# A hybrid decoder layer: first merge in another order, scans copied by VectorE, square roots one SwiGLU group later

**Profiler page.** The page is one execution under the profiler, slowest core; times in us unless marked ns, Lnnn a source line. Parts: engine busy times, 40 slices in busy tenths (PEclk is TensorE's granted clock), DMA queues, the critical chain, the costliest instruction groups (busy, mean ns, idle before and its releaser), DMA issues.

```text
span 1228.8 us, 18327 instructions; the slowest of 8 cores (1211.2 to 1228.8 us)
## 1 busy us (share of the span) xinstructions
PE 1021.5 (83%) x5824; PEld 481.4 (39%) x5824; DVE 646.5 (53%) x959; ACT 509.7 (41%) x735; POOL 172.9 (14%) x301
## 2 busy tenths in 40 slices
PE   2635677996767989899989998999989999899994
PEld 1232233542323443346434443446434444454441
...
DMA  9994999799946754776985746936434457354321
GB/s 217 205 199 93 146 170 202 198 151 231 172 83 140 217 186 138 206 194 152 218 204 154 206 113 152 308 97 206 139 103 120 146 189 257 133 177 151 106 95 69
DMA packets 85421, 204.07 MB, mean 166 GB/s; under 512 B 33168, under 2 KB 36304, under 8 KB 85328
## 3 DMA queue, kind: packets, MB, share of 16 engines
...
...
## 4 chain that ended last, share of the span: by engine, by line
PE 55%; DVE 13%; issue 11%; ACT 9%; DMA 6%; SPq 3%; POOL 2%; DVEq 0%; ACTq 0%; POOLq 0%
PE ps L804 28%; PE ps L979 5%; PE ps L952 5%; PE ps L1009 4%; DMA u_rows<-w 3%; PE ps L964 3%; PE ps L989 3%; DVE lcx L1353 2%; SPq L667 2%; PE ps L811 2%; DMA slot<-w_bf 1%; PE ps L999 1%; ACT hm L1020 1%; POOL A L766 1%; ACT L1111 1%
## 5 line engine op out<-in xcount | busy, mean ns | idle before, releaser
L804 PE MATMUL ps<-h,slot 128*128 128x512 bf16 x1216 | 279.1, 389 | 18.8 <-ACT ftmp L1020 17.9
L804 PE MATMUL ps<-hm,slot 128*128 128x512 bf16 x896 | 224.9, 403 | 22.3 <-DMA slot<-w_bf 9.5
L804 PEld LDWEIGHTS ps<-h,slot 128*128 128x128 bf16 x1216 | 119.8, 100 | 170.5 <-issue 37.4
L1484 DVE TENSOR_TENSOR hid<-ftmp,ps 128x512 bf16<-128x512 f32 x88 | 59.2, 684 | 190.9 <-ACT ftmp L1020 130.2
L804 PEld LDWEIGHTS ps<-hm,slot 128*128 128x128 bf16 x896 | 89.3, 102 | 141.0 <-issue 52.6
L1020 ACT ACTIVATE ftmp<-ps 128x512 f32<-128x512 f32 x88 | 51.3, 597 | 92.3 <-PE ps L804 58.6
L979 PE MATMUL ps<-slot,hid 128*128 128x512 bf16 x384 | 87.5, 384 | 2.1 <-DVE hid L1484 2.1
L1020 ACT ACTIVATE hid<-ps,hcol 128x512 f32<-128x512 f32 x58 | 39.2, 685 | 114.9 <-PE ps L804 114.9
L1353 DVE SCALAR_TENSOR_TENSOR lcx<-a2r,colp_sb,lcx 128x512 f32<-128x512 bf16 (+1 forms) x96 | 74.2, 773 | 10.3
L720 POOL TENSOR_SCALAR rcol<-stat 128x1 f32<-128x1 f32 x80 | 20.8, 260 | 399.5 <-ACT hid L1144 148.7
L715 POOL DMA_DIRECT2D slot<-wall x64 | 35.8, 562 | 273.1 <-PE ps L804 203.4
...
## 6 DMA issues: line engine op xcount, KB each, us to landing
slot<-w_bf SPq DMA_DIRECT2D x185, 512.0 KB, 5.4
slot<-wall POOLq DMA_DIRECT2D x63, 512.0 KB, 12.0
w_bf<-slot SPq DMA_DIRECT2D x52, 512.0 KB, 10.4
x_res<-x SPq DMA_DIRECT2D x16, 512.0 KB, 9.8
out<-x_res SPq DMA_DIRECT2D x16, 512.0 KB, 3.4
w_bf<-wall POOLq DMA_DIRECT2D x11, 512.0 KB, 17.9
stmp<-x SPq DMA_DIRECT2D x10, 512.0 KB, 7.0
gB<-gains SPq DMA_DIRECT2D x8, 512.0 KB, 7.3
```

What stands on the lines that cost most here:

```text
L804: mm = e.matmul(bank, lhsT=w[:, c0 + k * step:c0 + k * step + 128], rhs=rhs(k), start=(k == 0), stop=(k == kt - 1))
L1484: e.tensor_tensor(out=blk(hid, i), in0=F(i % 2), in1=bank_of(("fu", b, i)), op=ALU.mult).then_inc(drained_by(("fu", b, i)), 1)
```

**Timings so far.**

| what | us |
|---|---|
| median of 3 runs (lowest, highest) | 1226.46 (1225.63, 1227.74) |
| time of the profiled execution | 1230.47 |
| span of its slowest core (core 6), all cores | 1228.8 (1211.2 to 1228.8) |
| busy: PE, DVE, ACT, POOL | 1021.5 (83%), 646.5 (53%), 509.7 (41%), 172.9 (14%) |
| weight loads of TensorE | 481.4 |
| granted TensorE clock, mean of core 6 | 0.932 of full speed |

**Computes.**

```python
h = rms_norm(x, g_mix)
z = h @ w_in + b_in                       # 3584 columns: u_a 512, u_b 1024, gates 2 x 1024
y_a = s5_mixer(u_a, ...)                  # scan; z = gelu(y); z * sigmoid(z @ w_glu + b_glu)
y_b = rglru_mixer(u_b, ...)
merged = gate_a * (y_a @ w_a_out) + gate_b * (y_b @ w_b_out)
x = x + merged @ w_o
h2 = rms_norm(x, g_ffn)
x = x + (silu(h2 @ w_ffn_gate) * (h2 @ w_ffn_up)) @ w_ffn_down      # 2816 hidden
x = x + sigmoid(rms_norm(x, g_ple_gate) @ w_ple_gate + b_ple_gate) * rms_norm(p @ w_ple, g_ple)
return rms_norm(x, g_final)

# rglru_mixer, per head of 64 channels
r, ig = sigmoid(xh @ w_r + b_r), sigmoid(xh @ w_i + b_i)
log_a = -8 * r * softplus(-lru_lambda)
a, mult = exp(log_a), sqrt(-expm1(2 * log_a))
h[t] = a[t] * h[t-1] + mult[t] * ig[t] * xh[t]
```

**Patch.** It has three parts.

First, the start. The gate-b products (`h0`) move up between the gate-a products and behind k6. In the last list the S5 branch's GLU (`glm`, `gle`) comes first, then the last two gate products, then the S5 output products (new kind `pa0`), and only then the RG-LRU's, which take VectorE's sum with them (`mg0`, as the S5 ones did before). The loads of block 1's first two x tiles move from behind the first gate product to behind the start list, `xq`, `xs`, `xt` of block 1 move into the merge, and `ua`, `bi` one or two slots up. k6 builds its table in gC and gD instead of h2, and the x loads therefore wait for that.

Second, the copies of the scans into A3. VectorE makes them itself from block 1 on, behind its scans (24 copies of 128 x 512); POOL keeps the 8 of block 0. The semaphore has a new name, `a3_done`.

Third, the two square roots of `lg` are a step `lq` of their own on ScalarE. In the SwiGLU slots it comes one group behind `lg`, at the start behind it at once.

```diff
-                    ("lt", 0), ("lt", 1), ("lg", 0), ("k4", 0), ("k5", 0), ("sxm", 0), ("le", 0), ("lc", 2), ("lc", 3), ("ri", 2), ("ri", 3), ("k5", 1), ("sxa", 0), ("sxb", 0), ("ub", 4), ("ub", 5),
-                    ("lg", 1), ("lt", 2), ("lt", 3), ("sxc", 0), ("sxd", 0), ("lc", 4), ("lc", 5), ("sxm", 1), ("g0", 0), ("g0", 1), ("sxa", 1), ("sxb", 1), ("le", 1), ("g0", 2), ("g0", 3), ("ri", 4),
-                    ("ri", 5), ("sxc", 1), ("sxd", 1), ("ub", 6), ("ub", 7), ("lg", 2), ("lt", 4), ("lt", 5), ("lc", 6), ("lc", 7), ("g0", 4), ("g0", 5), ("k6", 0), ("sym", 0), ("le", 2), ("g0", 6),
-                    ("ri", 6), ("ri", 7), ("sya", 0), ("sya", 1), ("h0", 0), ("h0", 1), ("syb", 0), ("syb", 1), ("zt", 0), ("k6", 1), ("sym", 1), ("lg", 3), ("lt", 6), ("lt", 7), ("sya", 2), ("sya", 3),
-                    ("syb", 2), ("syb", 3), ("g0", 7), ("h0", 2), ("zt", 1), ("h0", 3), ("h0", 4), ("le", 3), ("h0", 5), ("h0", 6), ("h0", 7)):
+                    ("lt", 0), ("lt", 1), ("lg", 0), ("lq", 0), ("k4", 0), ("k5", 0), ("sxm", 0), ("le", 0), ("lc", 2), ("lc", 3), ("ri", 2), ("ri", 3), ("ub", 4), ("ub", 5), ("lg", 1), ("lq", 1), ("k5", 1), ("sxa", 0),
+                    ("sxb", 0), ("lt", 2), ("lt", 3), ("sxc", 0), ("sxd", 0), ("lc", 4), ("lc", 5), ("sxm", 1), ("g0", 0), ("g0", 1), ("sxa", 1), ("sxb", 1), ("le", 1), ("g0", 2), ("g0", 3), ("ri", 4),
+                    ("ri", 5), ("h0", 0), ("h0", 1), ("ub", 6), ("ub", 7), ("lg", 2), ("lq", 2), ("sxc", 1), ("sxd", 1), ("lt", 4), ("lt", 5), ("lc", 6), ("lc", 7), ("g0", 4), ("g0", 5), ("h0", 2), ("h0", 3),
+                    ("k6", 0), ("sym", 0), ("le", 2), ("g0", 6), ("ri", 6), ("ri", 7), ("lg", 3), ("lq", 3), ("sya", 0), ("sya", 1), ("syb", 0), ("syb", 1), ("zt", 0), ("h0", 4), ("h0", 5), ("k6", 1), ("sym", 1),
+                    ("lt", 6), ("lt", 7), ("le", 3), ("sya", 2), ("sya", 3), ("syb", 2), ("syb", 3), ("g0", 7), ("zt", 1)):
...
-        if (kind, i) == ("g0", 0):
-            add("xl", 1, 0)
-            add("xl", 1, 1)
-    for kind, b, i in (("xl", 1, 2), ("xl", 1, 3), ("pb0", 0, 0), ("pb0", 0, 1), ("xq", 1, 0), ("pb0", 0, 2), ("xq", 1, 1), ("xs", 1, 0), ("pb0", 0, 3), ("pb0", 0, 4), ("xs", 1, 1), ("pb0", 0, 5),
-                       ("xt", 1, 0), ("pb0", 0, 6), ("pb0", 0, 7), ("glm", 0, 0), ("gle", 0, 0), ("gle", 0, 1), ("xt", 1, 1), ("glm", 0, 1), ("gle", 0, 2), ("gle", 0, 3)):
+    for kind, b, i in (("xl", 1, 0), ("xl", 1, 1), ("glm", 0, 0), ("gle", 0, 0), ("gle", 0, 1), ("glm", 0, 1), ("gle", 0, 2), ("gle", 0, 3), ("h0", 0, 6), ("h0", 0, 7), ("xq", 1, 0), ("xq", 1, 1), ("xl", 1, 2), ("xl", 1, 3),
+                       ("pa0", 0, 0), ("pa0", 0, 1), ("pa0", 0, 2), ("xs", 1, 0), ("pa0", 0, 3), ("pa0", 0, 4), ("xs", 1, 1), ("pa0", 0, 5), ("xt", 1, 0), ("pa0", 0, 6), ("pa0", 0, 7), ("xt", 1, 1)):
...
-                     ("F5", (("ri", 1), ("lt", 0), ("lt", 1), ("lg", 0), ("lc", 2), ("ub", 3))), ("F6", (("lc", 3),)), ("F7", (("le", 0),)), ("F8", (("ub", 4), ("ri", 2))),
...
+                     ("F5", (("ri", 1), ("lt", 0), ("lt", 1), ("lg", 0), ("lc", 2), ("ub", 3))), ("F6", (("lq", 0), ("lc", 3),)), ("F7", (("le", 0),)), ("F8", (("ub", 4), ("ri", 2))),
...
-                elif kind == "le":
-                    v0 = 8 * (4 * b + i)
-                    if i == 0 and b > 0:
-                        e.wait_ge(*fill_of(("pb", b - 1, 7)))
+                elif kind == "le" and b == 0:
+                    v0 = 8 * i
...
-                        e.tensor_copy(out=blk(A3, m), in_=lru_buf(b, m, 2)).then_inc(a3_p, 1)
+                        e.tensor_copy(out=blk(A3, m), in_=lru_buf(b, m, 2)).then_inc(a3_done, 1)
...
-                    for k, m in enumerate(tiles):
+                elif kind == "lq":
+                    v0 = 8 * (4 * b + i)
+                    for k, m in enumerate((2 * i, 2 * i + 1)):
                         e.wait_ge(lru_a, v0 + 3 + k)
                         e.activation(out=lru_buf(b, m, 2), in_=lru_buf(b, m, 2), func=AF.Sqrt).then_inc(lru_a, 1)
...
-                    p3, p4 = h2_f[:, 0:1024], h2_f[:, 1024:2048]
+                    p3, p4 = gC[:], gD[:]
...
+                    if b > 0 and i == 0:
+                        e.wait_ge(*fill_of(("pb", b - 1, 7)))
+                    if b > 0:
+                        for m in tiles:
+                            e.tensor_copy(out=blk(A3, m), in_=lru_buf(b, m, 2)).then_inc(a3_done, 1)
```

More of the change, by code:

```diff
@@ L279, in slab_table @@
             add((kind, b, i // 2), (E_UA if kind == "ua" else E_UB) + i // 2, 2048, (kind, b, i + 1))
-        elif kind in ("mg", "g0", "h0", "pb0", "mg0"):
+        elif kind in ("mg", "g0", "h0", "pa0", "mg0"):
             if kind in ("mg", "g0") and i % 2 == 0:
                 add(("ga", b, i // 2), E_GA + i // 2, 2048, ("ga", b, i + 1))
-            if kind in ("mg", "mg0") and i % 4 == 0:
+            if kind in ("mg", "pa0") and i % 4 == 0:
                 add(("pa", b, i // 4), E_PA + i // 4, 2048, ("pa", b, i + 3))
@@ L286, in slab_table @@
                 add(("gb", b, i // 2), E_GB + i // 2, 2048, ("gb", b, i + 1))
-            if kind in ("mg", "pb0") and i % 2 == 0:
+            if kind in ("mg", "mg0") and i % 2 == 0:
                 add(("pb", b, i // 2), E_PB + i // 2, 2048, ("pb", b, i + 1))
@@ L321, in uses_of @@
         return [("ga", b, i // 2)]
-    if kind == "pb0":
-        return [("pb", b, i // 2)]
+    if kind == "pa0":
+        return [("pa", b, i // 4)]
     if kind == "h0":
@@ L645, in sp @@
                 elif kind == "xl":
-                    if b == 1 and i >= 2:
+                    if b == 1 and i < 2:
+                        e.wait_ge(set_v, SET_V["out"])
+                    elif b == 1:
                         e.wait_ge(gout_a, 4)
+                        e.wait_ge(xq_a, 4 + i - 1)
                     elif i >= 2:
@@ L927, in pe @@
                     dense(("gb", b, i), slab(("gb", b, i // 2)), (i % 2) * 1024, 128, 8, lambda k: blk(hm[b % 2], k))
-                elif kind == "mg0":
+                elif kind == "pa0":
                     if i == 0:
@@ L1091, in act @@
                     if i % 2 == 0:
-                        e.wait_ge(a3_p, 2 * pair)
+                        e.wait_ge(a3_done, 2 * pair)
                         e.wait_ge(lru_v, 8 * pair)
@@ L1125, in act @@
                 elif kind == "h0":
-                    if i == 2:
-                        e.wait_ge(set_v, SET_V["out"])
+                    if i in (0, 6):
+                        e.wait_ge(set_v, SET_V["out" if i else "E"])
                     evict(("gb", b, i), gate1(i), bank_of(("gb", b, i)), AF.Tanh, bias=hc(C_BIN + 20 + i), scale=0.5)
@@ L1440, in dve @@
                                            in1=blk(A4, i).rearrange("q (s c) -> q c s", c=NCH), op0=ALU.add, op1=ALU.mult).then_inc(glu_v, 1)
-                elif kind == "pb0":
+                elif kind == "pa0":
+                    t = gate0(i)
+                    e.wait_ge(*drain_of(("ga", b, i)))
+                    e.wait_ge(*fill_of(("pa", b, i)))
+                    e.scalar_tensor_tensor(out=t, in0=t, scalar=1.0, in1=bank_of(("pa", b, i)), op0=ALU.add, op1=ALU.mult).then_inc(drained_by(("pa", b, i)), 1)
+                elif kind == "mg0":
                     t = gate1(i)
@@ L1445, in dve @@
                     e.scalar_tensor_tensor(out=t, in0=t, scalar=1.0, in1=bank_of(("pb", b, i)), op0=ALU.add, op1=ALU.mult).then_inc(drained_by(("pb", b, i)), 1)
[L1446 to L1450 removed]
+                    e.wait_ge(*drain_of(("pa", b, i)))
                     e.wait_ge(*drain_of(("pb", b, i)))
[L1452 removed]
                     if i > 0:
                         e.wait_ge(mrg_v, i)
[L1455 removed]
+                    e.tensor_tensor(out=blk(hid, i), in0=t, in1=gate0(i), op=ALU.add).then_inc(mrg_v, 1)
                 elif kind == "mg":
```

27 lines of the change are left out of this document (10 added, 17 removed), and 16 rows, old and new, of the table at.

**Outcome.** The kernel now needs 2.5% less time.

The changed kernel takes 1194.97 us (median of 4, 1193.61 to 1197.56) against 1226.05 for the kernel before (median of 4, 1225.21 to 1227.74). The ratio is 0.9747, interval 0.9727 to 0.9768: 31 us faster. The profiled execution took 1195.50 us, 35.0 less than that of the kernel before (1230.47). In some executions the cores of one die run at a lower granted clock and take longer; ratios use the other executions, and stages come from cores that are not slowed (cores 0 to 3 in e2_copies, the cores of 0.94 and more in e9_again to e12_both_moves).

What follows compares the result with a forecast made beforehand. It took PE and DMA both to be near their limit in the first block. Terms 12.5 - 3 + 19.4 + 5.6 = 34.5 us, less 2.5, gave 32 us off: 1194.5 us at the median, range 1182 to 1211.

Steps and rivals of the forecast that it cites:

- Part 1: First merge: gate products moved up and S5 products ahead of the RG-LRU's save 12.5 us, 1.5 of it clock.
- The anchor: First merge: the second transposition back of z stays at 172 us within 3 us.
- what is left behind it: First merge, from z's second transposition to the output projection: 34.0 us of work in the new order, 11 us less.
- The 1.5 us of clock: Block 0's output projection: the shorter wait ahead wins back 1.5 us on 32 matmuls that took 9.91 instead of 7.0.
- Part 2: Behind the first merge: weights and write-backs, with little DMA spare, take 3 us back, bounds 0 to 8.
- a sign of being wrong: Before 340 us: PE waits of over 2 us for slabs would show that too little was taken back for weights.
- Parts 3 and 4: Block 0's SwiGLU: square roots one group later and scan copies on VectorE save 19.4 us, bounds 10 and 24.
- One step: SwiGLU stages: each of the 12 pairs gets one more table load of 1.28 us, 15.4 us of ScalarE in all.
- Blocks 1 and 2: Their SwiGLU: Silu 2.5 us sooner, the next 0.7 late, clock 1; 2.8 us saved in each, 5.6 in all.
- the 2.5 us set aside: Whole kernel, no place given: 2.5 us off the gain for copies and new waits of under a microsecond.
- Weights: Rival, chance 0.14: weights become the pace of block 0, gain 15.6 us, time 1211.
- The rival on switches: Rival, chance 0.05: extra table switches show at all 12 pairs, 15.4 us on the path, gain 16.6, time 1210.

Runs made afterwards that it cites:

- e2_copies: The kernel before with only the scan copies moved from POOL to VectorE from block 1 on; ratio 0.9990 to the kernel before.
- e9_again: The changed kernel, unchanged, run again as a neighbour on the same chip; ratio 0.9784 (0.9655 to 0.9914) to the kernel before.
- e12_both_moves: The changed kernel with the S5 state's rounding ahead of the third pair's scans and block 1's S5 input products one group later; SwiGLU 0 took 141.5 us.
- e5_start_roots: The changed kernel with the scans copied by POOL in all blocks; ratio 0.9838 to the kernel before.
- e3_roots: The kernel before with only the square roots one group later in the SwiGLU; ratio 0.9943 to the kernel before.
- e4: The kernel before with copies on VectorE and square roots later, the start as before; ratio 0.9897 to the kernel before.
- e1_start: The changed kernel with POOL's copies and the square roots directly behind the exponentials, so only the start's new order; ratio 0.9910 to the kernel before.
- e10_no_root_switch: The changed kernel with Relu in place of Sqrt in blocks 1 to 3, so values differ; ratio 0.9815 (0.9693 to 0.9938) to the kernel before.
- e7_switch: The changed kernel with one more ScalarE table switch per SwiGLU pair, an Exp behind the roots; ratio 0.9841 to the kernel before.

**Why the prediction was right, and where it was not.**

The total, 1194.5 forecast and 1194.97 measured, is closer than its terms are, and that is luck. By the prediction's own steps:

- **Part 1, forecast 12.5.** Measured 6.3 until the output projection starts and 1.4 in it, 7.7. The projection was to start near 206 and starts at 210.65. The anchor held (second transposition of z at 172.84, forecast 172 within 3). The mis-sized term is "what is left behind it": 34.0 us forecast, 37.8 measured on core 6 (210.65 - 172.84). The 16 GLU products took 5.34 us instead of 3.5, at the lower clock behind a wait; the transposition waited 1.38 us for VectorE's scaling, which the sum had at nothing, the last wait was 3.21 instead of 2.7, and z's eviction 0.6 over; one of the four transpositions (0.45) came only behind the projection's start. The 1.5 us of clock in the projection came as forecast.
- **Part 2, forecast -3.** PE's waits for slabs in SwiGLU 0 are 1.3 us (median of the cores; 2.0 in e9_again), so about half. One core of eight has a single one above the 2 us that the prediction names as a sign of being wrong (core 3, 2.69 us at 280.97). The waits were 4.0 us in e5_start_roots, so the 3 us are not out of place. The write-backs also take time back where this part did not look: in POOL's copies, as long as they are on POOL.
- **Parts 3 and 4 in SwiGLU 0, forecast 19.4.** Measured 19.1. The pieces: no wait for Silu at the first and third pair, as said; at the fourth 2.39 instead of 4.59 us; the S5 input products end their wait 60.6 us after the stage's start instead of 76.9, 16.2 us sooner where 13.4 was forecast; the wait at the third pair stayed with 9.89 us, as said. A copy took 0.418 us, forecast 0.4. One step failed: not each of the 12 pairs gets a load more, but 10 do.
- **Blocks 1 and 2, forecast 5.6.** Measured 2.0 and 1.7, and block 2's down projection gives 1.3 of that back. PE's waits for Silu were to fall from 4.5 to about 1 us in each block and fell to 2.8 (of the 2.5 us that Silu comes sooner 1.7 show), and 1.1 us of new waits for VectorE's `hid` came on (0.5 with the roots alone). With the roots alone these stages gain 2.4 and 3.8 us, and in SwiGLU 2 the copies take 2 us of it back (98.8 and 98.7 with POOL's copies, 100.8 and 100.9 with VectorE's); in SwiGLU 1 their effect is within 1.2 us to either side. With the 2.5 us set aside for copies and small waits the forecast was 3.1 for 3.7 measured.
- **Not forecast: the PLE stages, 4.3 and 4.0 us.** 2.5 and 1.6 of them are waits of PE for `hm` evictions (4.2 and 1.6 us before, 1.7 and 0 after, medians), gone in all kernels with the start's new order and there in all four without it (before, e2, e3, e4), so the start is their cause; e1_start alone gained 3.7 us in each of the two stages. The prediction put nothing there and gave no reason. Another part is shorter waits for slabs (2.3 and 1.8 us before, 1.2 and 0 after), which vary from run to run. Why the first vanish was not tried; the kernel deals out two banks in turn to products of several kinds, so a step moved early can shift whose eviction a later one meets.
- **Rivals.** Weights did not become the pace with the copies on VectorE, though DMA is at 0.99 for 100 us of SwiGLU 0. The rival on switches is decided by e3_roots, where 10 more of them came with a gain, and by e10_no_root_switch: 2.9 us of cost in the SwiGLUs and 3.7 by the cores' ends for all 22 loads, where the rival had 15.4 for the added ones alone. e7_switch shows how near it was: 12 more cost 11.5 us.
- **Table switches.** The Trainium skill (ScalarE: Activation LUTs, "What ACT_TABLE_LOAD costs") has 2.66 us for a switch, about half of it the load and half a drain. The trace agrees on the load, 1.28 us, and shows no drain: 0.02 us lie between the load and its neighbours. The Trainium skill's rule to batch by table set (same page, "Table sets: the hidden batching unit") went against the change and is not borne out for the 10 switches added; it is for the 12 of e7_switch.

So the sign, the place and the size of the largest term were right, and the closeness of the total is the sum of two accidents. First, in the stages part 1 fell 4.8 us short and SwiGLU 1 and 2 1.9, the other stages lost 3.0 that were not forecast, the PLE stages gave 8.3 that were not forecast, and SwiGLU 0 gave 19.1 where 19.4 less the 3 of part 2 was the forecast, 2.7 more. With the 2.5 us set aside, which have no stage of their own, this makes 35.8 us in the stages against 32. Second, the prediction carried the 4.0 us by which the profiled execution lay above the median over to the new kernel, where they are 0.5 (1195.50 and 1194.97). The profiled executions differ by 35.0 us, 3 more than forecast, the medians by 31.1.
